# The first norm's gains on transposed tiles, the second scores ahead of the first probabilities, and weight splits five units ahead

## The diff under test

Three parts. The first norm's gain, so far a row spread over the partitions by two matmuls and multiplied in before the transposes, is now applied while the transposed tiles are split (as in the other norms), and ScalarE and VectorE split these rows ahead of the first weights. In the attention, TensorE does the second queries and scores before it takes the first probabilities, and ScalarE and VectorE follow. And `NW` goes from 4 to 5, with the units of the hand-placed splits moved up by one.

```diff
-NW = 4
+NW = 5
-WARM_START = 40
+WARM_START = 36
-G0_BANKS = (1, 3)
...
-    return 1 if n == 0 or t in ("h", "hq", "q") else KT // 2
+    return 1 if t in ("h", "hq", "q") else KT // 2
...
@@ SyncE
-            sp.dma_start(g_row[:, :], gains[0, 0:1]).then_inc(g_row_loaded, 16)
             sp.dma_start(h_own[:, :], x_own).then_inc(x_loaded["o"], 16)
+            sp.dma_start(gain_t[:, :, :], gains_t).then_inc(gain_t_loaded, 16)
             sp.dma_start(h_halo[:, :], x_halo).then_inc(x_loaded["h"], 16)
...
@@ TensorE
             pe.wait_ge(ident_done, 1)
-            keep_warm(0, WARM_START // 2)
-            pe.wait_ge(ones_set, 1)
-            pe.wait_ge(g_row_loaded, 16)
-            for o, b in enumerate(G0_BANKS):
-                nc.tensor.matmul(ps[:, b, :], ones[:, :], g_row[:, half_of(o)], start=True, stop=True).then_inc(g_spread, 1)
-            keep_warm(0, WARM_ROWS)
+            keep_warm(0, WARM_START)
...
             scores(0)
             for e in range(2):
-                if e:
-                    keep_warm(TR, WARM_SCORES)
                 pe.wait_ge(w_lo, U_Q + e + 3)
                 own_pass(XQ, 0, WL, U_Q + e + 2, second_q[e], BANK, last=KT - 1).then_inc(unit_done, 1)
-            probs_back(0)
+            keep_warm(TR, WARM_SCORES)
+            queries(1)
             mask_rows(1, 0)
-            values(0)
-            queries(1)
             mask_rows(1, 1)
             pe.wait_ge(q_copied, 2)
             scores(1)
+            probs_back(0)
+            values(0)
             out_units(0, lambda: probs_back(1))
@@ ScalarE
             square_h(0, "h")
+            for q in range(2):
+                xt_hi(0, "o", q)
             act.wait_ge(first_loaded, 16)
             nc.scalar.activation(WH[0][:, 0:UNIT // 2], raw[0][:, 0:UNIT // 2], ACT.Copy).then_inc(first_hi, 1)
-            for q in range(2):
-                xt_hi(0, "o", q)
...
-            hi(U_Q + 2)
+            hi(U_Q + 3)
...
             exps(0, 1)
+            queries(1)
             copy_probs(0)
             out_hi(0)
-            queries(1)
-            hi(U_O + 1)
-            hi(U_O + 2)
             exps(1, 0)
             exps(1, 1)
+            hi(U_O + 2)
+            hi(U_O + 3)
             copy_probs(1)
-            hi(U_O + 3)
+            hi(U_G1)
             out_hi(1)
-            hi(U_G1)
             hi(U_G1 + 1)
+            hi(U_G1 + 2)
@@ VectorE
             def normed_0(t):
                 dve.wait_ge(h_root, TILE[0, t] + 1)
-                for o, b in enumerate(G0_BANKS):
...
+                for c in ([half_of(0), half_of(1)] if t == "o" else [slice(0, D)]):
+                    nc.vector.tensor_scalar(xn[t][:, c], h_tile[t][:, c], h_rstd[t][:, 0:1], None, ALU.mult).then_inc(x_ready, 1)
...
+            xt_lo(0, "o", 0)
+            scale_xt_halo(0)
+            xt_lo(0, "o", 1)
             dve.wait_ge(first_hi, 1)
...
-            for i in range(1, NW):
+            for i in range(2, NW):
                 lo(U_G0 + i)
...
             queries(0)
-            lo(U_Q + 2)
+            lo(U_Q + 3)
             dve.wait_ge(sink_turned, 1)
             maxima(0)
-            lo(U_Q + 3)
+            queries(1)
             normalise(0)
-            queries(1)
+            maxima(1)
             lo(U_O)
             out_lo(0)
-            maxima(1)
             lo(U_O + 1)
             normalise(1)
             lo(U_O + 2)
+            lo(U_O + 3)
             out_lo(1)
-            lo(U_O + 3)
             lo(U_G1)
+            lo(U_G1 + 1)
```

More of the change, by code:

```diff
@@ L88 @@
 XT_BEFORE = {(0, "o"): 0, (0, "h"): 2, (1, "h"): 3, (1, "o"): 4, (2, "h"): 6, (2, "o"): 7, (3, "o"): 9}
-XP_BEFORE = {(0, "o"): 0, (0, "h"): 2, (1, "h"): 3, (1, "o"): 4, (2, "h"): 12, (2, "hq"): 13, (2, "o"): 14, (2, "q"): 22, (3, "o"): 24}
-GAIN = {(1, "h"): 0, (1, "o"): 0, (2, "h"): 1, (2, "o"): 1, (2, "hq"): 2, (2, "q"): 2, (3, "o"): 3}
+XP_BEFORE = {(0, "o"): 0, (0, "h"): 8, (1, "h"): 9, (1, "o"): 10, (2, "h"): 18, (2, "hq"): 19, (2, "o"): 20, (2, "q"): 28, (3, "o"): 30}
+GAIN = {(0, "h"): 0, (0, "o"): 0, (1, "h"): 1, (1, "o"): 1, (2, "h"): 2, (2, "o"): 2, (2, "hq"): 3, (2, "q"): 3, (3, "o"): 4}
 KV_BANK = 4
@@ L243, in build_trunk @@
     g_post = sb("g_post", [P, D], at=at_ln)
-    g_row = sb("g_row", [1, D], at=at_ln)
-    gain_t = sb("gain_t", [P, 4, KT])
+    gain_t = sb("gain_t", [P, 5, KT])
     at_ws = here()
@@ L262, in build_trunk @@
     half = sb("half", [P, 1])
-    ones = sb("ones", [1, P])
     b_ones = sb("b_ones", [P, P + HALO], F32R)
@@ L306, in build_trunk @@
     pool_set, ident_done, ws_zero = sem("pool_set"), sem("ident_done"), sem("ws_zero")
-    ones_set, g_row_loaded, g_spread, ws_placed = sem("ones_set"), sem("g_row_loaded"), sem("g_spread"), sem("ws_placed")
+    ws_placed = sem("ws_placed")
     shifted, proj_free = sem("shifted"), sem("proj_free")
@@ L382, in build_trunk @@
     OUT_T = (6, 7)
-    xt_scaled = {n: t_own[:, (1 - FIRST[n]) * BANK:(2 - FIRST[n]) * BANK].rearrange("p (k t) -> p k t", k=KT) for n in (1, 2)}
+    xt_scaled = {n: t_own[:, c * BANK:(c + 1) * BANK].rearrange("p (k t) -> p k t", k=KT) for n, c in ((0, 0), (1, 1), (2, 0))}
     def chunk(c):
@@ L456, in _ @@
                     load_spatial()
-                    sp.dma_start(gain_t[:, :, :], gains_t).then_inc(gain_t_loaded, 16)
                 if i == 8:
-                    sp.wait_ge(g_spread, 2)
                     load_ln(0)
@@ L494, in _ @@
                                     base=0, pattern=[[-1, P]], channel_multiplier=1).then_inc(ident_done, 1)
-            nc.gpsimd.memset(ones[:, :], 1.0).then_inc(ones_set, 1)
             nc.gpsimd.memset(ws_oo[0:CHUNK, :, CHUNK:P], 0.0).then_inc(ws_zero, 1)
@@ L1001, in xt_hi @@
                 act.wait_ge(x_tr, XT_BEFORE[n, t] + q + 1)
[L1002 to L1005, removed]
+                if t == "h":
+                    act.wait_ge(x_scaled, n + 1)
+                    nc.scalar.activation(xs_part(n, t, ks, 0), xt_scaled[n], ACT.Copy).then_inc(x_hi, 1)
                     return
@@ L1195, in _ @@
             exps(0, 1)
+            queries(1)
             copy_probs(0)
             out_hi(0)
-            queries(1)
-            hi(U_O + 1)
-            hi(U_O + 2)
             exps(1, 0)
             exps(1, 1)
+            hi(U_O + 2)
+            hi(U_O + 3)
             copy_probs(1)
-            hi(U_O + 3)
+            hi(U_G1)
             out_hi(1)
-            hi(U_G1)
             hi(U_G1 + 1)
+            hi(U_G1 + 2)
             square_own(3, 0)
             square_own(3, 1)
-            hi(U_G1 + 2)
+            hi(U_G1 + 3)
             for q in range(2):
@@ L1213, in _ @@
             square_h(3, "o")
-            hi(U_G1 + 3)
+            hi(U_G1 + 4)
             ffn(1)
@@ L1257, in xt_lo @@
                     return
-                if n == 0 or t == "h":
-                    nc.vector.tensor_tensor(xs_part(n, t, ks, 1), xt_scaled[n] if n else view, f(xs_part(n, t, ks, 0)), ALU.subtract).then_inc(x_lo, 1)
+                if t == "h":
+                    nc.vector.tensor_tensor(xs_part(n, t, ks, 1), xt_scaled[n], f(xs_part(n, t, ks, 0)), ALU.subtract).then_inc(x_lo, 1)
                     return
@@ L1386, in _ @@
             first, second = slice(0, UNIT // 2), slice(UNIT // 2, UNIT)
+            xt_lo(0, "o", 0)
+            scale_xt_halo(0)
+            xt_lo(0, "o", 1)
             dve.wait_ge(first_hi, 1)
             nc.vector.tensor_tensor(WL[0][:, first], raw[0][:, first], f(WH[0][:, first]), ALU.subtract).then_inc(first_lo, 1)
-            for q in range(2):
-                xt_lo(0, "o", q)
             xt_lo(0, "h", 0)
@@ L1396, in _ @@
                 lo(i)
-                split_bias(i)
+                if i < N_V:
+                    split_bias(i)
             for c in range(N_V):
@@ L1449, in norm @@
                     xt_lo(n, "hq", 0)
-                    half_lo(U_Q, 0)
+                    half_lo(U_Q + 1, 0)
                 xt_lo(n, "o", 0)
@@ L1497, in _ @@
             xt_lo(2, "q", 0)
-            half_lo(U_Q, 1)
+            half_lo(U_Q + 1, 1)
             xt_lo(2, "q", 1)
-            lo(U_Q + 1)
+            lo(U_Q + 2)
             def rope(src, a, b, dst, table, heads, prod, prod_count, rot):
@@ L1586, in _ @@
             residual(3, "o")
-            half_lo(U_G1 + 1, 0)
+            half_lo(U_G1 + 2, 0)
             xt_lo(3, "o", 0)
-            half_lo(U_G1 + 1, 1)
+            half_lo(U_G1 + 2, 1)
             xt_lo(3, "o", 1)
             dve.wait_ge(h_root, TILE[3, "o"] + 1)
-            for i in range(2, NW):
+            for i in range(3, NW):
                 lo(U_G1 + i)
@@ L1659 @@
                       mix_post[0], ffn_post[0], mix_post[1], ffn_post[1]])
-    gains_t = np.ascontiguousarray(gains[1:5].reshape(4, KT, P).transpose(2, 0, 1))
+    gains_t = np.ascontiguousarray(gains[0:5].reshape(5, KT, P).transpose(2, 0, 1))
     bs_t = np.asarray(a_b_s)[0].T
```

## What the kernel has to compute

```python
def rms_norm(x, g):
    y = xf * lax.rsqrt(jnp.mean(xf * xf, axis=-1, keepdims=True) + EPS)
    return (y * g).astype(x.dtype)
...
for layer in range(DEPTH):
    if layer == N_A_LAYERS:
        k_band, v_band = shared_kv(h, kv_norm, w_kv, cos, sin)
    hn = rms_norm(h, norm_mix_pre[layer])
    mix = gmlp_mixer(hn, ...) if layer < N_A_LAYERS else swa_sink_mixer(hn, k_band, v_band, ...)
    h = h + rms_norm(mix, norm_mix_post[layer])
    ff = swiglu(rms_norm(h, norm_ffn_pre[layer]), f_w_gate_up[layer], f_w_down[layer])
    h = h + rms_norm(ff, norm_ffn_post[layer])
```

## The kernel as it stood

| | |
|---|---|
| time, median of 3 runs | 457.31 us (457.3 to 458.21) |
| the profiled execution's own time | 458.57 us |
| its span on the slowest core | 456.8 us (cores: 453.8 to 456.8) |
| PE busy | 438.3 us (96%), 2080 matmuls |
| PE weight loads busy | 351.2 us (77%) |
| DVE busy | 341.6 us (75%); one `lo` of a unit 2.285 us |
| ACT busy | 280.1 us (61%); one `hi` of a unit 1.914 us |
| DMA | 110.62 MB, mean 242 GB/s; about 330 GB/s from 11 to 57 us and from 345 us to 425 us |
| PE busy in 0-20, 20-60, 285-305, 305-325, 325-345 us | 16.3, 37.7, 18.6, 19.5, 16.5 us |
| PE busy in 60-140 and 180-285 us | all of it |

### Its profile

One profiled execution on the slowest core, in us unless ns is written; L12 is line 12 of the kernel. 1 busy time (PEld: TensorE's weight loads), 2 busy tenths in 40 slices (PEclk: granted clock), 3 DMA queues, 4 the chain that ended last, 5 costly groups with the idle time before them and its releaser, 6 DMA issues.

```text
span 456.8 us, 5386 instructions; the slowest of 8 cores (453.8 to 456.8 us)
## 1 busy us (share of the span) xinstructions
PE 438.3 (96%) x2080; PEld 351.2 (77%) x2080; DVE 341.6 (75%) x357; ACT 280.1 (61%) x330; POOL 29.7 (6%) x50
## 2 busy tenths in 40 slices
PE   7899899999999999999999999989898999999994
PEld 5688687777887787888888888878666788888883
DVE  4793698999517979666776755288898899998783
ACT  3881983745326877466644743367577987777661
POOL 3002001000001510000000000121000100000000
PEclk9999999999999999999999999989999999999999
DMA  7999924976529667656656557371699999999951
GB/s 190 339 310 335 329 99 151 304 282 231 184 93 289 219 208 259 232 220 207 254 187 238 220 202 258 102 267 24 206 298 337 362 300 324 347 331 344 340 218 46
DMA packets 17243, 110.62 MB, mean 242 GB/s; under 512 B 2675, under 2 KB 2675, under 8 KB 4670
## 3 DMA queue, kind: packets, MB, share of 16 engines
q1 hardware_dynamic: 17122, 109.98, 71.5%
q10 hardware_dynamic: 96, 0.30, 0.3%
HBM read 109.49 MB, written 0.52 MB: 241 GB/s over the span
## 4 chain that ended last, share of the span: by engine, by line
PE 74%; DVE 10%; ACT 6%; DMA 6%; issue 2%; POOL 1%; SPq 0%; DVEq 0%; POOLq 0%; ACTq 0%
PE ps L560 47%; PE ps L567 20%; DVE WL L1226 5%; DMA b_low<-b_below 4%; ACT WH L957 2%; DMA raw<-weights 2%; PE ps L693 1%; DVE XS L1263 1%; PE ps L707 1%; PE ps L706 1%; PE ps L695 1%; PE ps L669 1%; ACT b_hi L1043 1%; ACT prob L1176 1%; ACT XS L1010 1%
## 5 line engine op out<-in xcount | busy, mean ns | idle before, releaser
L1226 DVE TENSOR_TENSOR WL<-raw,WH 128x2048 fp32r<-128x2048 f32 x96 | 218.1, 2285 | 45.1 <-ACT WH L957 44.6
L957 ACT ACTIVATE WH<-raw 128x2048 fp32r<-128x2048 f32 x98 | 185.9, 1914 | 30.5 <-PE ps L560 16.1
L560 PE MATMUL ps<-WH,XS 128*128 128x512 f32 (+1 forms) x496 | 123.9, 390 | 1.2 <-DVE XS L1259 0.6
L560 PEld LDWEIGHTS ps<-WH,XS 128*128 128x128 f32 x496 | 91.4, 188 | 21.6 <-DVE XS L1263 1.2
L560 PE MATMUL ps<-WL,XS 128*128 128x512 f32 (+1 forms) x248 | 65.7, 386 | 0.0
L560 PE MATMUL ps<-WH,HS 128*128 128x512 f32 x240 | 59.6, 390 | 0.0
L560 PEld LDWEIGHTS ps<-WL,XS 128*128 128x128 f32 x248 | 46.2, 188 | 9.5
L560 PEld LDWEIGHTS ps<-WH,HS 128*128 128x128 f32 x240 | 44.9, 188 | 9.4
L567 PE MATMUL ps<-WH,XS 128*128 128x512 f32 (+1 forms) x160 | 44.5, 401 | 3.8 <-DVE XS L1259 1.6
L567 PE MATMUL ps<-WL,XS 128*128 128x512 f32 (+1 forms) x160 | 43.1, 393 | 0.2
L567 PEld LDWEIGHTS ps<-WH,XS 128*128 128x128 f32 x160 | 29.0, 193 | 11.4 <-DVE XS L1259 2.4
(11 more groups left out here) (176 smaller groups left out, 398.3 us busy)
## 6 DMA issues: line engine op xcount, KB each, us to landing
raw<-weights SPq DMA_DIRECT2D x98, 1024.0 KB, 11.3
ln<-ln_gb SPq DMA_DIRECT2D x4, 512.0 KB, 14.7
g_post<-gains SPq DMA_DIRECT2D x4, 512.0 KB, 9.5
raw<-weights SPq DMA_DIRECT2D x2, 512.0 KB, 9.9
h_own<-x_own SPq DMA_DIRECT2D x1, 512.0 KB, 4.7
y<-xn_own SPq DMA_DIRECT2D x2, 256.0 KB, 2.1
h_halo<-x_halo SPq DMA_DIRECT2D x1, 256.0 KB, 5.6
ws_oo<-ws_first SPq DMA_DIRECT2D x1, 256.0 KB, 19.8
```

The source lines that it names most:

```text
L560: mm = nc.tensor.matmul(dst, own_part(x, k, part), half_weights(w, u)[:, slot * width:(slot + 1) * width], start=k == first, stop=k == last)
L957: nc.scalar.activation(WH[i % WB][:, :], raw[r][:, :], ACT.Copy).then_inc(w_hi, 1)
L1226: nc.vector.tensor_tensor(WL[RAW[i][0]][:, :], raw[RAW[i][0]][:, :], f(WH[i % WB][:, :]), ALU.subtract).then_inc(w_lo, 1)
```

## Timing with the edit

Change in run time: +1.5%.

| | before | after |
|---|---|---|
| median of the times | 457.88 us (10 runs) | 465.61 us (10 runs) |
| median of the undisturbed runs | 457.5 us (8 of the 10) | 464.3 us (6 of the 10) |
| ratio after / before | | 1.0148, 95% interval 1.0124 to 1.0172 |
| spans of the cores, profiled run | 453.8 to 456.8 us | 457.1 to 464.8 us |

In some executions the cores of a die run at a lower clock whatever the kernel; the medians in the first row hold such executions, while the second row, the ratio and every time further down leave them out. The change makes the kernel slower by 1.5%, 6.8 us. The profiled execution is the longest of the six (466.6 us), and longer by 8.0 us than the profiled one of before (458.57 us), so what is read from its trace adds up to 8.0 us. The cores, which lay within 3.0 us of each other, now lie within 7.7 us, and the metric takes the slowest.

A forecast was written before the change was run, and what follows sets the result against it. TensorE is busy 96% of the span, so only its 18.5 us of gaps and anything put into its way count. Attention +4.8, start 0, norms -0.8 and -0.4 us sum to +3.6 us: 460.9 us, range 457.3 to 463.3 us.

The forecast's parts named there:

- The load's wait: Attention, ahead of the first scores: ScalarE waits for U_O+1's load, copies kT at 329.3 instead of 324.46 us; cost 4.8 us.
- TensorE's clock: Attention, behind the wait for kT: no term given; first scores to output projection's second half taken as about the same 22 us.
- The new order and the splits behind the scores: Attention, first scores to output projection's second half: second scores earlier, splits ahead of copies; about the same 22 us.
- The first stage: Slab 4 still waits for DVE's v_halo, set by a load landing at 45.42 us: -0.5 to +0.4 us, taken as 0.
- The two norms: FFN norms: the waits for DVE's WL go at the first, -0.8 us; at the second about -0.4 us.
- The rival of a faster kernel: Load lands sooner, second scores' new place hides the rest, norms' and start's gains remain: 455.8 us; chance of faster 0.13.
- 1.3 us at the start: First norm and splits come about 1.3 us sooner, but slab 2 starts where it did; kept as gain only in the rival.

## Looking back

### Why the prediction was right in its direction and too small

The main cause of the measured outcome is one wait. With the splits five units ahead, ScalarE's two splits ahead of its copy of kT became those of U_O and U_O+1, and the load of U_O+1 is held back until VectorE has placed the values. On the slowest core it landed 6.5 us after it was issued; ScalarE stood idle for 7.91 us until then, split the unit in 1.91 us and only then copied kT. TensorE's first scores waited 5.15 us instead of 0.35 us (3.5 to 5.6 us over the cores), and behind that wait it ran at half clock, which cost 2.5 us more. With that one unit put into a buffer that is free early, and no instruction moved, the kernel took 455.7 us instead of 464.3 us (an estimated 0.9 us of this is the chip's, see below).

ScalarE's order is what makes a load into a stall: the transposes of the keys were done at 325.8 us and their copy began at 330.98 us, when the split ended. The Trainium skill, PSUM — Partial Sum Buffer, section "Engine vs sequencer instructions", says that the queues of ScalarE, VectorE and GpSimd are strict FIFO; the trace agrees.

**The load's wait: right, in mechanism and size.** The prediction said that kT would come 8.4 us after the copy of the values and the first scores 4.8 us late. Measured on the slowest core: 8.3 us, and 4.8 us. The size is in part luck: the load took 6.5 to 7.0 us on four cores and 4.8 to 5.0 us on the other four, and the first scores stood 3.1 to 5.3 us further behind the mask rows than on the same cores before.

**TensorE's clock: the step that was left out.** The prediction took the stretch behind the wait as "about the same 22 us as before", with every matmul at its duration of before. It took 23.77 us. This is the step that failed: a wait was priced without the matmuls behind it. At half clock the first scores took 1.98 instead of 1.10 us, and the eight matmuls of the second queries 3.78 instead of 2.13 us: +2.5 us. With the unit loaded early the same stretch took 21.24 us, and 21.24 + 2.53 is 23.77. With transposes run on TensorE in the wait, and kT as late as ever, the scores took 1.10 us and 3.6 us came back, uncertain by about 1.6 us. The Trainium skill, TensorE: Matmul & The Clock Gate, section "Wait — 56ns, not 53.3ns?", gives a start-to-start of 426.7 ns for 512 columns cold and 215.7 ns warm; worked out from it, eight matmuls would lose an estimated 1.7 us, and the trace, with 1.65 us, agrees.

**The new order and the splits behind the scores: sized at nothing, worth 1.0 us.** The stretch took 22.23 us before and 21.24 us with the unit loaded early. The gain was there, under the clock's cost.

**The first stage: sized at 0 with a bound of +0.4 us, measured at +2.8 us on the slowest core; the second step that failed.** The prediction saw rightly that slab 4 would wait for VectorE's v_halo and that a load sets it. It missed what came with it. The bias split still stood in ScalarE's way until that load landed (46.61 us, 1.2 us later than in the trace before; over the cores it landed at 43.3 to 46.6 us, before at 43.4 to 45.4 us, and no run shows why), and slab 4 started 1.2 us later than before. TensorE, which had caught up because unit 7 was split already, waited 2.88 us in one piece instead of 0.79 and 1.48 us in two, and the clock was low behind it: eight matmuls took 3.56 instead of 1.98 us, the other 1.6 us. Over the eight cores the wait was up to 3.04 us, and the clock fell on three of them. With the bias split moved behind the next unit's, 2.7 us of the loss were gone (1.0089 times before instead of 1.0148); where the wait for kT had been removed as well, the same move gave 1.7 us and 0.6 to 1.4 us. So 2.8 us is at the upper end of what this stage costs.

**The two norms: right.** Forecast -0.8 and -0.4 us, measured -1.1 us between the first stage and the second norm (-0.9 us of it by 175 us, behind the first FFN norm) and -0.3 us from there to the mask rows.

So the sum was 3.6 us where the slowest core shows 8.0 us: 4.8 as forecast; 2.5 for the clock less 1.0 for the order, where nothing was put down; 2.8 in the first stage, where nothing was put down; 1.4 off at the norms; and 0.3 us behind. It was given for one core, too, while both new waits differ from core to core and the metric takes the slowest. The rival of a faster kernel was put at 455.8 us; by its own terms, 1.2 us at the norms and 1.3 us at the start off 457.3 us, it would have been 454.8 us. It did not come.

Not all of the 8.6 us between the kernel after and the one with the early load are the edit's. The kernel before took 457.5 us where the kernel after was measured, and 456.6 us on a chip on which its cores at full clock had a median span of 453.5 us; on the chip of the early load they had 453.4 us. Taken as 456.6 us there too, the early load is at 0.998 times before, and it gave back an estimated 7.7 us, against the 7.3 us that wait and clock come to on the slowest core. The bias load, ahead of which nothing differs, landed at 41.5 to 45.1 us in that run and at 43.3 to 46.6 us in the kernel after; in two further kernels with the same first stage, that with the split of U_O+1 moved and that with the transposes in the wait, at 41.4 to 45.0 us. Why it varies stays open.

### What to carry to other kernels

When a look-ahead count is raised, list for each place at which the splits stand by hand which unit they now name, and whether its load can have been issued by then; on an engine that works in order, one unit loaded late holds all that stands behind it. A new wait on TensorE is priced with the matmuls behind it as well: here half clock came behind some waits of 1.8 us and behind all eight waits for kT, of 3.5 to 5.6 us, so ask what those matmuls cost at half clock. And before an order is blamed, free the buffer that the wait is for: one changed constant turned a loss of 6.8 us into a gain, of 2 us in the median span of the cores at full clock and an estimated 0.9 us in the time.

### What was not expected of the hardware

The same wait was followed by a fallen clock on some cores and not on others. With ScalarE's split of U_O+1 moved behind the first exponentials, all eight cores waited 1.82 to 1.85 us ahead of the second scores; four of them then took 3.78 us for the eight matmuls of the output projection and four 2.19 to 2.21 us. The first two rows are core 0 of that kernel, the last two are core 1 at the same place:

```profile
330.39 1.99 PE L868 MATMUL ps<-kT,qT 64*64 64x128 f32 x32 [1.82 <-ACT qT L1156]
...
337.63 3.78 PE L554 MATMUL ps<-WH,OS 128*128 128x512 f32 x8 [0.70 <-ACT OS L1174]
...
329.96 1.10 PE L868 MATMUL ps<-kT,qT 64*64 64x128 f32 x32 [1.83 <-ACT qT L1156]
...
334.61 2.19 PE L554 MATMUL ps<-WH,OS 128*128 128x512 f32 x8 [0.70 <-ACT OS L1174]
```

In the kernel after, slab 4's wait of 2.65 to 2.95 us was followed by a low clock on three cores, and one of 3.04 us on a fourth was not. The same 1 MB load of U_O+1 landed 4.8 to 5.0 us after its issue on four cores and after 6.5 to 7.0 us on the other four. Both widen the spread of the cores (from 3.0 to 7.7 us between the fastest and the slowest here), and the slowest sets the time.
